# One core, two transformer blocks: where 96 small matmuls stand between the first expert steps, and five weight loads in halves or whole

## What was changed

Three edits. `BY_HALVES`, `HALF_USED` and the semaphore `w_half` go: all loads of the ring are issued whole, at `w_used`. The function `weights` is cut into 16 groups of six matmuls, and each group stands behind one k of `gate_up(0, 2)` and `gate_up(0, 3)`. The transposes of pair 0 no longer stand ahead of `gate_up(1, 0)` but behind its k = 5; so that this step may start, it waits for silu having read the gate product (`silu_ready`) and no more for DVE's product (`hid_ready`), which the step with c = 2 waits for in its place.

```diff
-BY_HALVES = (5, 8, 12, 11, 13)
-HALF_USED = tuple(max(q for q in range(s) if PLACE[q] == PLACE[s]) for s in BY_HALVES)
...
-                if step in BY_HALVES:
-                    r, w = PLACE[step], (wgp, wup, wdp)[c // 2]
-                    n_half = BY_HALVES.index(step)
-                    for j in range(2):
-                        if j == 0:
-                            sp.wait_ge(w_half, n_half + 1)
-                        else:
-                            sp.wait_ge(w_used, used_up(HALF_USED[n_half]))
-                        n = slice((2 * (c % 2) + j) * CHUNK, (2 * (c % 2) + j + 1) * CHUNK)
-                        by_e = ring_w[r].rearrange("p (e j) n -> p e j n", e=2)
-                        sp.dma_start(by_e[:, :, j, :], w[2 * g:2 * g + 2, :, n].rearrange("e p n -> p e n")).then_inc(w_in_g[r], 16)
-                    return
                 load_step(step, [((wgp, wup, wdp)[c // 2], e, c % 2) for e in (2 * g, 2 * g + 1)], parts)
...
-            def weights():
-
-                o = use()
-                for g in range(PAIRS):
-                    for m in range(3 * TT):
-                        mm = pe.matmul(o[:, 2 * g:2 * g + 2], G[:, m % TT, pair_cols(g)], c3[:, m // TT, m % TT, 2 * g:2 * g + 2],
-                                       start=m == 0, stop=m == 3 * TT - 1, skip_group_check=True)
-                mm.then_inc(t_done, 1)
+            weight_out = []
+
+            def weights(g):
+
+                if g == 0:
+                    pe.wait_ge(slots_ready, 1)
+                    weight_out.append(use())
+                o = weight_out[0]
+                for m in range(3 * TT):
+                    mm = pe.matmul(o[:, 2 * g:2 * g + 2], G[:, m % TT, pair_cols(g)], c3[:, m // TT, m % TT, 2 * g:2 * g + 2],
+                                   start=m == 0, stop=m == 3 * TT - 1, skip_group_check=True)
+                if g == PAIRS - 1:
+                    mm.then_inc(t_done, 1)
...
-            def gate_up(g, i):
+            def gate_up(g, i, beside=lambda k: None):
 
                 step = STEPS * g + i
                 c = i if g else FIRST_PAIR[i]
                 if g and c == 0:
+                    pe.wait_ge(silu_ready, g)
+                    pe.wait_ge(x_copied, 4 + 2 * g)
+                if g and c == 2:
                     pe.wait_ge(hid_ready, g)
-                    pe.wait_ge(x_copied, 4 + 2 * g)
...
-                    if k == 3 and step in HALF_USED:
-                        mm.then_inc(w_half, 1)
+                    if k < 7:
+                        beside(k)
                 mm.then_inc(w_used, 1)
...
-                        if (c, b) == (0, 1) and step in HALF_USED:
-                            mm.then_inc(w_half, 1)
...
-                gate_up(g, 2)
-                move(g, 1)
-                gate_up(g, 3)
-                move(g, 2)
                 if g == 0:
-                    pe.wait_ge(slots_ready, 1)
-                    weights()
-                transpose(g)
-                move(g, 3)
-                if g == 0:
-                    gate_up(1, 0)
+                    gate_up(0, 2, weights)
+                    weights(7)
+                    gate_up(0, 3, lambda k: weights(8 + k))
+                    weights(15)
+                    gate_up(1, 0, lambda k: transpose(0) if k == 5 else None)
+                else:
+                    gate_up(g, 2)
+                    move(g, 1)
+                    gate_up(g, 3)
+                    move(g, 2)
+                    transpose(g)
+                    move(g, 3)
```

More of the change, by code:

```diff
@@ L73 @@
 WHOLE = range(5, PAIRS - 1)
-BY_HALVES = (5, 8, 12, 11, 13)
-HALF_USED = tuple(max(q for q in range(s) if PLACE[q] == PLACE[s]) for s in BY_HALVES)
-assert HALF_USED == (0, 1, 6, 4, 7)
 QK_ORDER = (0, 4, 1, 5, 2, 6, 3, 7)
@@ L356, in program @@
         fin_scaled = sem("fin_scaled")
-        y_half, w_half = sem("y_half"), sem("w_half")
+        y_half = sem("y_half")
         n_tp, n_hi, n_lo = sem("n_tp"), sem("n_hi"), sem("n_lo")
```

## The computation

```python
def hierarchical_moe(hn, w_router_group, w_router_expert, w_gate, w_up, w_down):
    # 4 groups of 8 experts: the best group, then the best 2 experts in it
    ...
    comb = jnp.sum(jax.nn.one_hot(ids, N_EXPERTS) * weights[..., None], axis=1)
    out = jnp.zeros((b * s, d), jnp.float32)
    for e in range(N_EXPERTS):                    # 32 experts, D_EXPERT = 256
        hid = jax.nn.silu(t @ w_gate[e]) * (t @ w_up[e])
        out = out + (hid @ w_down[e]).astype(jnp.float32) * comb[:, e:e + 1]
    return out.astype(hn.dtype).reshape(b, s, d)
```

## Baseline

| | us |
|---|---|
| median of 3 runs | 2208.81 (2208.18 to 2210.3) |
| the profiled execution | 2207.76 |
| its span, first to last instruction | 2206.0 |
| PE busy | 2156.0 (98% of the span) |
| DVE busy | 1314.9 (60%) |
| ACT busy | 900.7 (41%) |
| queue of SP's loads | 503.40 MB, 66.8% of 16 engines' span |

### One profiled run, no edit

The page is one execution under the profiler, slowest core; times in us unless marked ns, Lnnn a source line. Parts: engine busy times, 40 slices in busy tenths (PEclk is TensorE's granted clock), DMA queues, the critical chain, the costliest instruction groups (busy, mean ns, idle before and its releaser), DMA issues.

```text
span 2206.0 us, 31962 instructions
## 1 busy us (share of the span) xinstructions
PE 2156.0 (98%) x12039; PEld 1707.9 (77%) x12039; DVE 1314.9 (60%) x1792; ACT 900.7 (41%) x1192; POOL 22.7 (1%) x42
## 2 busy tenths in 40 slices
PE   9999999999999899999999999999999999999998
PEld 8888888655555555888888888888888888888886
DVE  7797565432222225575667665678777777764444
ACT  5664454521111113554444454554444443433343
POOL 1000000000000000000000000000000000000000
PEclk9999999999999999999999999999999999999999
DMA  7566476899999999656655555556666666666664
GB/s 253 172 188 215 137 215 248 347 411 425 427 428 427 427 425 349 186 179 212 210 164 165 159 166 184 166 153 191 190 187 187 188 190 189 187 209 195 192 192 141
DMA packets 276768, 522.58 MB, mean 237 GB/s; under 512 B 21120, under 2 KB 193200, under 8 KB 261168
## 3 DMA queue, kind: packets, MB, share of 16 engines
q1 hardware_dynamic: 272128, 503.40, 66.8%
q0 software_dynamic: 4528, 17.63, 2.3%
HBM read 516.73 MB, written 7.36 MB: 238 GB/s over the span
## 4 chain that ended last, share of the span: by engine, by line
PE 84%; DMA 10%; DVE 4%; ACT 1%; issue 1%; SPq 0%; ACTq 0%; DVEq 0%
PE acc L784 30%; PE acc L805 24%; PE acc L808 12%; PE ps L1253 7%; DMA mw_late<-in_w_expert_gate 7%; DMA mw<-in_w_expert_up 3%; PE acc L1332 2%; DVE wlo L2135 1%; PE tp L893 1%; PE ps L961 1%; PE tp L1190 0%; PE tp L976 0%; PE ps L908 0%; PE tp L1200 0%; PE tp L990 0%
## 5 line engine op out<-in xcount | busy, mean ns | idle before, releaser
L2135 DVE TENSOR_TENSOR wlo<-raw,whi 128x1024 fp32r<-128x1024 f32 x568 | 671.0, 1221 | 207.1 <-ACT whi L1601 202.7
L805 PE MATMUL acc<-xhl,whi 128*128 128x512 f32 x2496 | 790.6, 398 | 1.6 <-DVE wlo L2135 0.7
L1601 ACT ACTIVATE whi<-raw 128x1024 fp32r<-128x1024 f32 x568 | 578.8, 1054 | 352.2 <-DMA raw<-in_w_down 131.9
L808 PEld LDWEIGHTS acc<-xhl,wlo 128*128 128x128 f32 x2496 | 468.9, 188 | 110.8
L808 PE MATMUL acc<-xhl,wlo 128*128 128x256 f32 x2496 | 490.8, 278 | 0.0
L805 PEld LDWEIGHTS acc<-xhl,whi 128*128 128x128 f32 x2496 | 381.4, 189 | 5.8 <-issue 3.0
L784 PE MATMUL acc<-whi,xhl 128*128 128x512 f32 x480 | 156.0, 395 | 0.0
L784 PE MATMUL acc<-whi,ah 128*128 128x512 f32 x336 | 130.7, 389 | 0.0
L784 PE MATMUL acc<-wlo,ah 128*128 128x512 f32 x336 | 130.7, 389 | 0.0
L784 PE MATMUL acc<-whi,al 128*128 128x512 f32 x336 | 130.7, 389 | 0.0
L1253 PE MATMUL ps<-mw,xg_turn 128*64 128x256 f32 x960 | 111.9, 386 | 12.9 <-DMA mw<-in_w_expert_up 12.9
(11 more groups left out here) (472 smaller groups left out, 2495.1 us busy)
## 6 DMA issues: line engine op xcount, KB each, us to landing
raw<-in_w_in SPq DMA_DIRECT2D x352, 256.0 KB, 3.0
raw<-in_w_up SPq DMA_DIRECT2D x352, 256.0 KB, 2.9
raw<-in_w_down SPq DMA_DIRECT2D x176, 256.0 KB, 3.2
mw<-in_w_expert_up SPq DMA_DIRECT2D x20, 2048.0 KB, 19.5
mw<-in_w_expert_down SPq DMA_DIRECT2D x20, 2048.0 KB, 18.7
raw<-in_w_out SPq DMA_DIRECT2D x128, 256.0 KB, 3.1
mw<-in_w_expert_up SPq DMA_DIRECT2D x24, 1024.0 KB, 11.3
mw<-in_w_expert_down SPq DMA_DIRECT2D x22, 1024.0 KB, 12.0
```

The lines of the kernel that those rows point to most:

```text
L805: pe.matmul(out(ct).rearrange("p (m n) -> p m n", m=2), wh[:, ct * P:ct * P + P], ahl[:, :, k, :], start=first, stop=False, skip_group_che ...
L808: mm = pe.matmul(out(ct)[:, S:2 * S], wl[:, ct * P:ct * P + P], ahl[:, 0, k, :], start=False, stop=last, skip_group_check=True)
L1601: act.activation(whi[:, m % RING, :], raw[:, m % RING, :], ACT.Copy).then_inc(hi_ready, 1)
L2135: dve.tensor_tensor(wlo[:, m % RING, :], raw[:, m % RING, :], whi[:, m % RING, :], ALU.subtract).then_inc(lo_ready, 1)
```

## Timing with the edit

The kernel needs nearly the same time, 0.15% more.

The change takes **2211.94 us** (median of 22 runs, 2210.50 to 2213.68) against 2208.24 (22 runs, 2206.51 to 2212.15) before: ratio 1.0015, 95% interval 1.0009 to 1.0021, that is +3.3 us (2.0 to 4.6); the medians themselves lie 3.7 apart. The forecast was 2210.8, +2.0. The time lies in the forecast range and within 0.2% of before, as forecast; the size does not agree, +2.0 where +3.3 was measured. The profiled execution took 2210.50 us, its span is 2208.7.

What follows compares the result with a forecast made beforehand. Loads set the pace from 545 to 818 us, the end inheriting PE's lateness at step 16's load; PE +2.5 us, less 0.5 of queue wait, gave +2.0 on 2208.81, so 2210.8 us, range 2206.4 to 2214.6.

Steps and rivals of the forecast that it cites:

- Bound: DMA queue never runs dry after step 16's load, so the end inherits PE's time at 458 us, 0.5 us aside.
- Point 1: On PE, the block of 96 small matmuls and its way in fill go: 2.5 us saved.
- Point 2: On PE, the slow `gate_up(1, 0)` behind the block, 5.36 us against 3.62 at a lowered clock, goes: 1.74 us saved.
- Point 3: On PE, each group of six costs 0.40 us with its width changes; 15 groups 6.0 us, bounds 2.3 to 8.1.
- Hidden groups: Rival, 0.15: small weights load during gate/up matmuls, groups cost next to nothing; PE −3.5 us, time 2207.0.
- Point 4: `gate_up(1, 0)` writes where silu reads, so it waits for silu: +0.6 us on PE.
- Point 5: Transposes split a step of 64 columns: +0.15 us on PE; the copy behind them is covered and costs nothing.
- Sum for PE: PE's terms together: 6.0 + 0.6 + 0.15 − 2.5 − 1.74 = +2.5 us at the first down step.
- Point 6: Five loads issued whole, first DMA 1.7 us later, gaps close before step 16: nothing, bounds −0.5 and +1.7 us.
- Point 7: Step 16's load issued at 460.4, landing 4.9 us later at 465.3 instead of 463.3: queue and end move +2.0 us.
- The queue starves: Rival, 0.15 together with one slow stretch: later first DMAs leave gaps open at step 16, queue 1.7 us later, 2212.5 us.
- The slow clock spreads: Rival: clock falls in interleaved steps, up to 1.74 us each; one fall 2212.5 (0.15 with starved queue), two 2214.3 (0.10).

Runs made afterwards that it cites:

- experiments 1 and 4: 1: kernel before with its five half loads whole, 0.9997. 4: the change with four groups of 24 small matmuls, 0.9996 whole, 0.9999 by halves.
- profile 2 of before: A second profile of the unchanged kernel before; first down step at 25.3 us, last down step at 460.0 us.

## Looking back

### Why the prediction was right or wrong

- **Bound.** Right. The end follows the landing of step 16's load: from there to the last down step it is 400.6 to 401.8 us in every profile in the table whose first down step is at 29.4 or earlier, the two with a fall of the clock near 820 us aside. That spread, 1.2 us, is as large as the loss at step 16, so the bound holds to about 1 us and no better: the landings of the change and of the same order with halves lie 1.1 us apart, their last down steps some 0.5.
- **Point 1**, 2.5 us for the block: right. Doubling it lengthened it from 2.5 to 5.0 (424.09 to the transposes at 429.06).
- **Point 2**, 1.74 us from the slow step: the size is right for the one profile that I read, the place and the cause too, but it came in two of three profiles of this kernel, and the end does not notice it. I should not have booked a clock level seen once as a term of the sum.
- **Point 3**, 0.40 for a group: 0.39 measured. *Hidden groups* is out: the groups stand 0.82 us apart. The reading of the earlier trace rows was too strict: its matmuls are counted to 422.96 + 0.39 = 423.35, so the small weight load at 423.27 began just inside them; the spacing decides, not this row.
- **Point 4**: behind the last k of `gate_up(0, 3)` the step could have started at 428.04 + 0.43 = 428.47; it starts at 429.17, 0.70 later, with the sixteenth group and 0.25 of waiting for silu in it. Forecast 0.6.
- **Point 5**: from the start of `gate_up(1, 0)` to the down step 433.37 − 429.17 = 4.20 against 4.03 for transposes and step in profile 2 of before: 0.17, forecast 0.15, and the copy is hidden.
- **Sum for PE**: +2.4 against the profile it was made from, forecast +2.5. Against an execution without the fall it is 29.4 − 25.3 = +4.1, of which the queue hides 1.0 to 1.3 by the landing of step 16's load.
- **Point 6 is the step that failed.** "I take nothing" for the whole loads was mis-sized: 1.1 to 1.5 us at step 16 (6.5 and 6.9 us to landing against 5.4 twice). My reason was that step 16 waits for PE anyway, so that gaps ahead of it close. It holds with PE on time (experiments 1 and 4). With the longer steps of point 3 the queue runs short first from 24 to 28 us behind the start of `gate_up(0, 0)`, with whole loads and with halves alike (244 and 262 GB/s). What parts the two comes later, from 40 to 50 us: 369 against 414 GB/s, which is 10 × 45 / 414 = 1.1 us, and in the 6 us from there to the issue of step 16's load the change does not catch up. As I read it, the gap lay too near to step 16 to close; why whole loads leave it is not shown. The change, and then the order of PE with halves (second run), columns as in the earlier trace rows:

```profile
427.97:431.97 4.00, 3.75 (x41) 2.15 (x37) 0.68 (x3) 0.38 (x1) 0.00 (x0) 1.00 0.74 244
443.97:453.97 10.00, 10.00 (x75) 6.20 (x76) 2.92 (x6) 0.97 (x2) 0.00 (x0) 1.00 0.98 369
```

```profile
429.15:433.15 4.00, 3.75 (x41) 2.15 (x37) 0.67 (x3) 0.38 (x1) 0.00 (x0) 1.00 0.81 262
445.15:455.15 10.00, 10.00 (x75) 6.21 (x76) 2.93 (x6) 0.97 (x2) 0.00 (x0) 1.00 1.03 414
```

- **Point 7**, +2.0: right for the order of PE alone (1.0009, twice, and 61.3 − 58.9 = 2.4 us at the landing); with point 6 the landing moved by 3.5 to 3.9 in place of 2.0.
- **The rivals.** *The queue starves* came true in size, 1.1 to 1.5 of its 1.7 us, but with another condition than I gave: not the later first DMAs by themselves, but together with a late PE. *The slow clock spreads* did not happen: 1.00 through both interleaved steps in all profiles with groups.
- **The range.** The −3.7 at its lower end is the shift of point 3 against the forecast, not PE's own time, which would be 2.5 − 3.7 = −1.2; by point 7 the end would then be at −1.7, so the bound comes out almost the same.

### What to carry to other kernels

Where a queue is the later bound, a part that costs nothing alone can cost beside another: here loads that start later, beside an engine that starts them later still. Price each part of a change once with the other and once without. Small matmuls of another tile width belong in few groups: here each pair of changes cost 0.24 us, more than the 0.15 of the six matmuls between them. And a term read from a single execution, a clock level above all, needs a second profile before it enters a sum.

### What the runs showed of the hardware that I had not expected

The fall of the granted clock behind the block of 96 comes in some executions and not in others of the same program (two of three profiles), and its 1.7 us of PE did not reach the end. The five half loads are worth 1.1 to 1.5 us at step 16 all together, and nothing there with only one or only four of them, with the first down step at 29.4 in all of them; why was not found.
